# Experts of 129 to 160 tokens as one job: the tokens past 128 in plain float32 on column quarters

## The chip, the cores and the metric

The kernel runs on one core of one Trainium2 chip. The metric is the device time of one execution in microseconds; the kernel before takes 1481.3 us (median of three runs, 1479.83 to 1481.69). The engines are TensorE (PE; its weight loads are listed apart as PEld), VectorE (DVE), ScalarE (ACT), GpSimd (POOL) and SyncE (SP), each with its own instruction stream, ordered among each other by semaphores. Matmuls read SBUF and write PSUM, which has eight banks of 128 partitions by 512 float32.

## The reference

Two encoder layers of width 1024 over 256 tokens, all in float32. Each layer has a token mixer (windowed attention beside a Fourier mixer) and a channel mixer; layer 0 has a dense SwiGLU, layer 1 the expert layer that this change is about:

```
logits = (t @ w_router).astype(jnp.float32)            # 256 tokens, 8 experts
top_vals, top_idx = lax.top_k(logits, TOP_K)           # TOP_K = 2
top_w = jax.nn.softmax(top_vals, axis=-1)
gates = jnp.sum(jax.nn.one_hot(top_idx, N_EXPERTS) * top_w[..., None], axis=1)
for e in range(N_EXPERTS):
    out = out + gates[:, e:e + 1] * swiglu(t, e_gate[e], e_up[e], e_down[e])
# swiglu: (silu(h @ w_gate) * (h @ w_up)) @ w_down, with 1024 x 3584 and 3584 x 1024 weights
```

For the inputs of this case the router gives the eight experts 30, 38, 118, 143, 20, 30, 89 and 44 tokens (512 in all, counted by evaluating the reference).

## The kernel before

Mixer 0, the dense SwiGLU, mixer 1 and the router come first and are outside the change but for the router's bookkeeping. Then every engine runs one loop over **jobs** (`njobs`, read from `jobtab`). A job is one expert with up to 128 of its tokens, and it streams that expert's whole weights once: 42 **granules** of 1 MB (128 partitions by 2048 float32), 28 for gate and up, 14 for down. The 3584 hidden columns are worked in four **strips** (1024, 1024, 1024 and 512 columns; `GU[s]` and `DN[s]` list the granules of a strip). Granules land in 11 slots (five in reused buffers, six in `raw`), in the order in which they are used; SP (L333) issues each load when the slot's former granule has been counted used (`w_used`), across job borders.

A job has one of two forms, chosen by a flag from `jobtab`:

- **small** (up to 64 tokens): plain float32. The tokens (`xF`, 64 columns) are the stationary operand, the granule is streamed as it landed. The gate product goes to partitions 64 to 127 of a bank and the up product to partitions 0 to 63, one after the other in program order, so two halves of the array's columns are in use. 168 matmuls a job; each is two MATMUL instructions in the trace, so 336.
- **large** (65 to 128 tokens): ACT copies each granule to `whi` (fp32r, L971), DVE computes `wlo = granule - whi` (L1265), and PE does three fp32r passes for each of 168 products (`mm3`): 12 MATMUL instructions per granule, 504 in all. `whi` and `wlo` have three slots each (`SPL`), so the split of granule g waits until granule g-3 is used.

An expert with more than 128 tokens gets a second job for the rest, after the eight first ones; its weights are then streamed a second time.

In both forms PE's order (`in_order`, L787 on) is: gate/up of strip 0; `scatter_last` (the former job's result times `selS`, added to `xs` by DVE); gate/up of strip 1; transposes of the activations (`act_T`); down products; and so on; near the end `gather_next` (the next job's tokens, picked from `hs` by `selG`) and the last down products, which cover the copies of the next job's tokens. DVE makes `selG` (`select_tokens`) for the next job and `selS` (`select_slots`) for this one between its `lo` instructions of strip 0.

Of the kernel before, what the change touches and what calls it, by code (L numbers as in the profile page):

```python
# [20 lines left out]
F32 = mybir.dt.float32  # L21
F32R = mybir.dt.float32r
I32 = mybir.dt.int32
ALU = mybir.AluOpType
# [19 lines left out]
NJ = 12  # L44
HALFP = P // 2

GW = 2048
# [33 lines left out]
C_PIDX = C_JOB + NE  # L81
C_FIRST = C_PIDX + 2
C_MORE = C_FIRST + NE
# [10 lines left out]
def build_trunk(nc, x, positions, norm_mix, w_in, q_norm, k_norm, sink, w_fmix, g_attn_out,  # L94
                g_fourier_out, w_out, norm_ffn, ffn_gate, ffn_up, ffn_down, w_router,
                e_gate, e_up, e_down, consts, out):
    with ExitStack() as ctx:
# [44 lines left out]
        cmp2 = pflat[:, 3200:3328].rearrange("p (t a b) -> p t a b", t=TT, a=NE)  # L142
        iota = pflat[:, 3840:3968]

        growrow = pflat[0:1, 0:1024]
# [13 lines left out]

        xT = hT[:].rearrange("p v k s -> p (v k s)")[:, 0:2 * KD * P].rearrange("p (k s v) -> p k s v", k=KD, v=2)  # L160
        xF = zflat[:, 1024:1024 + KD * HALFP].rearrange("p (k s) -> p k s", k=KD)

# [35 lines left out]
        big = cols(NE)  # L198
        over = cols(NE)
        before_ = cols(NE)  # L200
# [4 lines left out]
        sidx = cols(2)  # L205
        assert at[0] <= 640
# [53 lines left out]
        dn, mo = ffn_sems("d_"), ffn_sems("m_")  # L260
        fh_s = sem("first_half_of_strip_in_psum")

        hra_s, hrd_s = sem("router_hT_copied_act"), sem("router_hT_copied_dve")
# [16 lines left out]

        def read_wide(eng, n):

            return eng.value_load(jobtab[0:1, bass.ds(n + NJ, 1)], min_val=0, max_val=1)

# [209 lines left out]
        def _(pe):  # L494
# [321 lines left out]
            def large(n, *around):  # L816
# [44 lines left out]
                in_order(gu, down, act_T, act_ready, *around)  # L861

            def dense():
# [66 lines left out]
            with pe.Fori(0, njobs) as n:  # L930
                wide = read_wide(pe, n)

                def scatter_last():
                    pe.wait_ge(yc_s, n * 2 + 2)
# [11 lines left out]
                with pe.If(wide == 1):  # L946
                    pe.wait_ge(xlo_s, n * 2 + 2)
                    large(n, scatter_last, gather_next, y_free)
                with pe.Else():
                    pe.wait_ge(xlo_s, n * 2 + 2)  # L950
                    small(n, scatter_last, gather_next, y_free)
            pe.wait_ge(yc_s, njobs * 2 + 2)
            pe.wait_ge(gst_s, njobs + 1)
# [4 lines left out]
        def _(act):  # L958
# [237 lines left out]
            def large(n, start):  # L1196
# [25 lines left out]
                for s in range(STRIPS):  # L1222
# [6 lines left out]
                    if s + 1 < STRIPS:  # L1229
                        hi(*range(at_ + (5 if s == 0 else 6), GU[s + 1][-1] + 4))  # L1230

            for i in range(2):
                act.wait_ge(row_s, i + 1)
                copy(rows[:, 2 * i:2 * i + 2, :].rearrange("p a b -> p (a b)"), bank[2 + i][:], rowc_s)
# [3 lines left out]
            with act.Fori(0, njobs) as n:  # L1238
                wide = read_wide(act, n)
# [5 lines left out]
                with act.If(wide == 1):  # L1245
                    large(n, y_last)
                with act.Else():
                    small(n, y_last)
            act.wait_ge(w_used, njobs * JOBG + moe_base)
# [4 lines left out]
        def _(dve):  # L1254
# [232 lines left out]
            def router():  # L1487
# [18 lines left out]
                for c in range(2):  # L1506
# [9 lines left out]

                nc.vector.tensor_copy(sidx, cst[:, C_PIDX:C_PIDX + 2])
                link(nc.vector.tensor_copy(iota, cst[:, C_IOTA:C_IOTA + P]))
# [3 lines left out]
                first_, more, jrow = (cst[:, c:c + NE] for c in (C_FIRST, C_MORE, C_JOB))  # L1522
                nc.vector.tensor_scalar(big, count, float(P), None, ALU.is_gt)
                nc.vector.tensor_scalar(late, place, float(P), None, ALU.is_ge)
# [3 lines left out]
                link(nc.vector.scalar_tensor_tensor(out=shift, in0=before_, scalar=float(P), in1=more,  # L1528
                                                    op0=ALU.mult, op1=ALU.add))
# [16 lines left out]
                nc.vector.tensor_copy(jexp[:, 0:NE], jrow)  # L1546
                nc.vector.tensor_scalar(jexp[:, NJ:NJ + NE], count, float(HALFP), None, ALU.is_gt)
                nc.vector.tensor_scalar(over, count, float(P + HALFP), None, ALU.is_gt)
                link(tt(je, before_.unsqueeze(1).broadcast_to(over4),
                        jrow[:, 0:NJ - NE].unsqueeze(2).broadcast_to(over4), ALU.is_equal))  # L1550
                link(tt(je, je, big.unsqueeze(1).broadcast_to(over4), ALU.mult))
                tt(jc, je, over.unsqueeze(1).broadcast_to(over4), ALU.mult)
                link(tt(je, je, jrow.unsqueeze(1).broadcast_to(over4), ALU.mult))
# [8 lines left out]

            def select_tokens(to, tmp, io, done, step):

                for t in range(TT):
                    m = nc.vector.tensor_scalar(tmp[:, t * P:(t + 1) * P], io, gslot[:, 0, t:t + 1], None, ALU.is_equal)
                step(m)
                for t in range(TT):
                    m = nc.vector.scalar_tensor_tensor(out=to[:, t, :], in0=io, scalar=gslot[:, 1, t:t + 1],
                                                       in1=tmp[:, t * P:(t + 1) * P], op0=ALU.is_equal, op1=ALU.add)  # L1570
                m.then_inc(done, 1)

            def select_slots(to, tmp, idx, done, step):

                for c in range(2):
                    m = nc.vector.scalar_tensor_tensor(out=(tmp, to)[c], in0=rows[:, c, :], scalar=idx,
                                                       in1=rows[:, 2 + c, :], op0=ALU.is_equal, op1=ALU.mult)
                step(m)
                tt(to, to, tmp, ALU.add).then_inc(done, 1)

# [25 lines left out]
            def large(n, scattered, way_back, next_way_in):  # L1606
# [24 lines left out]
                for s in range(STRIPS):  # L1631
# [10 lines left out]
                    if s + 1 < STRIPS:  # L1642
# [6 lines left out]
                        lo(*range(at_ + (7 if s == 0 else 8), GU[s + 1][-1] + 4))  # L1649

            mix(0)
            swiglu(dn, TT, dense_base, dense_base, dense_granule)
# [10 lines left out]
            with dve.Fori(0, njobs) as n:  # L1663
                base_v[0] = n * STEPS
                wide = read_wide(dve, n)

                def scattered(t):

                    for c in range(2):
                        dve.wait_ge(sca_s, n * 4 + 2 * t + c + 1)  # L1670
                        add_x(4 + 2 * t + c, t, c, xadd_s)

                def way_back(idx):

                    select_slots(selS, tmpS, idx, gst_s, link)

                def next_way_in():

                    nc.vector.tensor_scalar(sidx, sidx, float(P), None, ALU.add)
                    link(nc.vector.tensor_scalar(iota, iota, float(P), None, ALU.add))  # L1680
                    select_tokens(selG, tmpS, iota, sel_s, link)

                with dve.If(wide == 1):
                    steps[0] = start_steps
                    large(n, scattered, lambda: way_back(sidx[:, 0:1]), next_way_in)
                    assert steps[0] == start_steps + STEPS
                with dve.Else():
                    steps[0] = start_steps
                    small(n, scattered, lambda: way_back(sidx[:, 1:2]), next_way_in)
                    assert steps[0] == start_steps + STEPS  # L1690
            for t in range(TT):
# [5 lines left out]
def constants():  # L1697
# [25 lines left out]
    c[:, C_PIDX + 1] = p % HALFP  # L1723
    c[:, C_FIRST:C_FIRST + NE] = e * P
    c[:, C_MORE:C_MORE + NE] = (NE - 1 - e) * P
    return c
# [23 lines left out]
```

## Time and profile before

| | before |
|---|---|
| device time, median of 3 (lowest, highest) | 1481.3 us (1479.83, 1481.69) |
| the profiled execution's own time | 1489.43 us |
| its span (first to last instruction) | 1487.6 us |
| mean granted TensorE clock, share of full | 0.977 |
| PE busy | 1365.2 us (92%) |
| DVE busy, ACT busy | 645.4 us (43%), 531.6 us (36%) |
| HBM read | 464.81 MB |

The span covers the profiled execution from its first to its last instruction; busy times are sums of an engine's instructions within it. The jobs run from 479.7 us to the end. PE's busy time counts overlapping matmuls once, and a matmul that streams while another one does is not told apart in it, so the share alone says little of what PE could still take.

### The profile page before, as it was taken

How to read it: one execution, taken by the hardware profiler on the slowest of the kernel's cores; microseconds unless marked ns; L12 is line 12 of the kernel's file. 1: busy time of each engine (PE TensorE's matmuls, PEld its weight loads, DVE VectorE, ACT ScalarE, POOL GpSimd, SP SyncE). 2: the span in 40 equal slices, each digit the busy share in tenths (PEclk: the TensorE clock that was granted, in tenths of full speed). 3: DMA queues.
4: the chain of work that ended last, by engine and by line, in shares of the span. 5: the costliest groups of instructions: out<-in, count | busy, mean ns of one | idle time of the engine just before them, and what ended most of it. 6: DMA issues, size and time to landing. Idle time of an engine off the chain costs nothing.

```text
span 1487.6 us, 16956 instructions
## 1 busy us (share of the span) xinstructions
PE 1365.2 (92%) x6252; PEld 884.3 (59%) x6253; DVE 645.4 (43%) x651; ACT 531.6 (36%) x584; POOL 11.5 (1%) x24
## 2 busy tenths in 40 slices
PE   7999999998987998878999999997988999997977
PEld 5777888887775333326788788533324788533323
DVE  5655544446544200105987888200202898200200
ACT  4654334344442000005677677100002677100000
POOL 0010000000000000000000000000000000000000
PEclk9999999999897999999999999999998999999999
DMA  9276455553035999999997998999999998999996
GB/s 339 94 123 221 177 197 187 182 196 128 1 115 199 376 409 411 413 411 410 412 397 275 386 365 310 361 412 408 412 410 412 412 400 312 361 414 407 412 411 271
DMA packets 125289, 466.60 MB, mean 314 GB/s; under 512 B 7447, under 2 KB 9623, under 8 KB 107192
## 3 DMA queue, kind: packets, MB, share of 16 engines
q1 hardware_dynamic: 124112, 462.63, 80.1%
q0 software_dynamic: 1120, 3.25, 1.6%
q8 instruction: 38, 0.62, 0.2%
q14 instruction: 11, 0.09, 0.0%
q10 hardware_dynamic: 8, 0.00, 0.0%
HBM read 464.81 MB, written 1.05 MB: 313 GB/s over the span
## 4 chain that ended last, share of the span: by engine, by line
PE 72%; DMA 20%; DVE 3%; issue 2%; ACT 2%; SPq 2%; ACTq 0%; DVEq 0%
PE bank L496 69%; DMA raw<-in_e_gate_dram 6%; DMA posT<-in_e_gate_dram 4%; DMA probsT<-in_e_gate_dram 3%; DMA probsT<-in_e_up_dram 2%; DMA raw<-in_e_down_dram 2%; DMA cst<-in_e_gate_dram 2%; SPq L333 2%; DVE wlo L1265 1%; ACT whi L971 1%; PE bank L845 1%; PE bank L800 1%; PE bank L519 1%; DVE hT L1265 0%; PE bank L690 0%
## 5 line engine op out<-in xcount | busy, mean ns | idle before, releaser
L496 PE MATMUL bank<-whi,hT 128*128 128x512 f32 (+1 forms) x1440 | 455.5, 394 | 18.7 <-DVE hT L1265 13.7
L1265 DVE TENSOR_TENSOR wlo<-raw,whi 128x2048 fp32r<-128x2048 f32 (+1 forms) x127 | 287.7, 2274 | 121.9 <-ACT whi L971 121.5
L496 PEld LDWEIGHTS bank<-whi,hT 128*128 128x128 f32 x1440 | 275.4, 193 | 80.2 <-issue 14.5
L496 PE MATMUL bank<-raw,zs 128*64 128x512 f32 x1056 | 291.2, 606 | 34.5 <-DMA probsT<-in_e_gate_dram 13.9
L971 ACT ACTIVATE whi<-raw 128x2048 fp32r<-128x2048 f32 x125 | 239.0, 1918 | 135.2 <-PE bank L496 135.2
L496 PE MATMUL bank<-wlo,hT 128*128 128x512 f32 (+1 forms) x720 | 281.1, 390 | 0.0
L1265 DVE TENSOR_TENSOR probs<-bank,zs 64x512 f32<-64x512 f32 x42 | 27.7, 683 | 520.1 <-PE bank L496 398.9
L496 PEld LDWEIGHTS bank<-raw,zs 128*64 128x64 f32 x1056 | 86.9, 138 | 187.9 <-issue 128.5
L496 PE MATMUL bank<-whi,actT 128*128 128x512 f32 x560 | 178.2, 394 | 0.9 <-DVE actT L1265 0.9
L496 PEld LDWEIGHTS bank<-wlo,hT 128*128 128x128 f32 x720 | 138.9, 193 | 27.1 <-issue 0.7
L496 PE MATMUL bank<-side,zs 128*64 128x512 f32 (+1 forms) x416 | 135.0, 573 | 14.5 <-DMA raw<-in_e_gate_dram 8.7
L1176 ACT ACTIVATE zs<-bank 64x512 f32<-64x512 f32 x42 | 25.0, 594 | 327.0 <-PE bank L496 327.0
L496 PEld LDWEIGHTS bank<-whi,actT 128*128 128x128 f32 x560 | 106.0, 189 | 24.2 <-issue 1.1
L1013 ACT ACTIVATE zs<-bank 128x256 f32<-128x256 f32 (+1 forms) x75 | 30.6, 425 | 231.5 <-PE bank L800 188.1
L496 PE MATMUL bank<-probsT,zs 128*64 128x512 f32 x192 | 97.0, 653 | 15.2 <-issue 8.2
L496 PE MATMUL bank<-wlo,actT 128*128 128x512 f32 x280 | 110.4, 394 | 0.0
L496 PE MATMUL bank<-cst,zs 128*64 128x512 f32 (+1 forms) x224 | 100.8, 594 | 8.8 <-DMA side<-in_e_gate_dram 8.8
L496 PE MATMUL bank<-posT,zs 128*64 128x512 f32 x192 | 91.8, 623 | 6.0 <-DMA cst<-in_e_gate_dram 5.8
L496 PEld LDWEIGHTS bank<-side,zs 128*64 128x64 f32 (+1 forms) x416 | 46.3, 147 | 69.1 <-issue 66.1
L1265 DVE TENSOR_TENSOR wlo<-side,whi 128x2048 fp32r<-128x2048 f32 x24 | 55.0, 2290 | 13.0 <-ACT whi L971 12.9
L496 PEld LDWEIGHTS bank<-wlo,actT 128*128 128x128 f32 x280 | 53.0, 189 | 11.5
L496 PEld LDWEIGHTS bank<-cst,zs 128*64 128x64 f32 (+1 forms) x224 | 31.3, 144 | 44.3 <-issue 44.3
(160 smaller groups left out, 966.9 us busy)
## 6 DMA issues: line engine op xcount, KB each, us to landing
raw<-in_e_down_dram SPq DMA_DIRECT2D x108, 1024.0 KB, 16.9
raw<-in_e_gate_dram SPq DMA_DIRECT2D x45, 1024.0 KB, 17.3
raw<-in_e_up_dram SPq DMA_DIRECT2D x45, 1024.0 KB, 18.0
side<-in_e_gate_dram SPq DMA_DIRECT2D x27, 1024.0 KB, 14.1
side<-in_e_up_dram SPq DMA_DIRECT2D x27, 1024.0 KB, 17.0
probsT<-in_e_up_dram SPq DMA_DIRECT2D x18, 1024.0 KB, 15.4
posT<-in_e_gate_dram SPq DMA_DIRECT2D x18, 1024.0 KB, 15.1
cst<-in_e_up_dram SPq DMA_DIRECT2D x18, 1024.0 KB, 17.1
```

Source lines behind the costliest of these rows:

```text
L333: sp.dma_start(dst, src).then_inc(done, 16)
L496: return nc.tensor.matmul(o, a, b, start=start, stop=stop)
L519: m = nc.tensor.transpose(bank[i][:, k * P:(k + 1) * P], hs[:, t, at_:at_ + P], ident)
L800: m = nc.tensor.transpose(bank[2 + h][:, b * P:(b + 1) * P], down_rows(actg[:, h, :], b), ident)
L845: m = nc.tensor.transpose(bank[6 + h][:, b * P:(b + 1) * P], down_rows(actg[:, h, :], b), ident)
L971: nc.scalar.activation(whi[:, off % SPL, :], src, ACT.Copy).then_inc(hi_ready, count)
L1013: return nc.scalar.activation(o, i, ACT.Copy).then_inc(s, 1)
L1176: nc.scalar.activation(sgate[0:HALFP, h, :], bank[h][HALFP:P, :], ACT.Silu).then_inc(mo.silu, 1)
L1265: return nc.vector.tensor_tensor(o, a, b, op)
```

## The change

Jobs now come in three kinds. Kind 2 (**tailed**) takes an expert of 129 to 160 tokens in one job: its first 128 tokens as a large job does, in three fp32r passes over the split granules, and its last up to 32 tokens (the tail) in plain float32, reading the granules as they landed. The tail's gate/up products go to the four column quarters of bank 6 (`row = (2 * v + h) * QUAR`: up and gate, each in two 512-column halves), its down products to the four quarters of bank 7 (two output halves, each as two partial sums). The tail has its own gather (`selGT`, 16 matmuls), transposes (16), activation (ACT and DVE on 64 partitions) and scatter (`selST`, 4 matmuls of 64 rows into banks 2, 3, 6 and 7, added to `xs` by DVE at the job's end). Only an expert of more than 160 tokens still gets a second job.

What differs in the order of a tailed job's PE stream: the tail's gather and `scatter_last` stand ahead of strip 0, `act_T(0)` follows `gu(0)` at once, and PE waits for `mo.lo` between the two halves of `gather_next`. Slots of an expert are now 256 apart (`SLOTS`), `select_tokens` makes `selGT` too in every job and in the router, and the branch on the kind is nested: kind 0, else kind 1, else kind 2; the other kinds raise the tail's semaphores at once.

```diff
+QUAR = P // 4
+FULL, SLOTS = P + QUAR, 2 * P
+TAIL_PE, TAIL_ACT, TAIL_DVE = 10, 10, 4
...
+            def tailed(n, scatter_last, gather_next, y_free):
...
+                def gu_main(s, q, v):
+
+                    i = GU[s][q] + v
+                    pe.wait_ge(lo_ready, base + i + 1)
+                    ks = 2 if s < 3 else 4
+                    for h in range(HALVES[s]):
+                        for kk in range(ks):
+                            k = ks * q + kk
+                            m = mm3(bank[2 * (1 - v) + h][:], xT[:, k, :, 0], xT[:, k, :, 1],
+                                    *block_of(i % SPL, kk * HALVES[s] + h), k == 0, k == KD - 1)
...
+                def gu_tail(s, q):
+
+                    w = [wait_landed(n, GU[s][q] + v) for v in range(2)]
+                    ks = 2 if s < 3 else 4
+                    for kk in range(ks):
+                        k = ks * q + kk
+                        for v in range(2):
+                            for h in range(HALVES[s]):
+                                at_ = kk * 512 * HALVES[s] + h * 512
+                                row = (2 * v + h) * QUAR
+                                m = mm(bank[6][row:row + QUAR, :], xtail[:, k, :], w[v][:, at_:at_ + 512],
+                                       k == 0, k == KD - 1)
+                    return m
+
+                def gu(s):
+
+                    if s == 0:
+                        pe.wait_ge(xlo_s, n * 2 + 2)
+                        pe.wait_ge(ta_s, n * TAIL_ACT + 1)
+                    gu_main(s, 0, 0)
+                    if s == 0:
+                        y_free()
+                    else:
+                        pe.wait_ge(ta_s, n * TAIL_ACT + 2 * s + 1)
+                    gu_tail(s, 0).then_inc(w_used, 1)
+                    if s:
+                        pe.wait_ge(mo.lo, n * CHUNKS + 2 * s)
+                    gu_main(s, 0, 1).then_inc(w_used, 1)
+                    for q in range(1, len(GU[s])):
+                        m = gu_tail(s, q)
+                        if q == len(GU[s]) - 1:
+                            m.then_inc(tp_s, 1)
+                        for v in range(2):
+                            gu_main(s, q, v).then_inc(w_used, 1)
...
+                def down_tail(s, d):
+
+                    i = DN[s][d]
+                    w = wait_landed(n, i)
+                    pe.wait_ge(ta_s, n * TAIL_ACT + 2 * s + 3)
+                    col = (d // 2) * QUAR
+                    for c in range(2):
+                        for kk in range(2):
+                            row = (2 * c + kk) * QUAR
+                            m = mm(bank[7][row:row + QUAR, :], actFT[:, 2 * (d % 2) + kk, col:col + QUAR],
+                                   w[:, (2 * kk + c) * 512:(2 * kk + c + 1) * 512], i == DN[0][0], i == JOBG - 1)
+                    return m
...
+                for k in range(KD):
+                    for t in range(TT):
+                        m = mm(bank[2][:, k * QUAR:(k + 1) * QUAR], hs[:, t, k * P:(k + 1) * P], selGT[:, t, :],
+                               t == 0, t == TT - 1)
+                m.then_inc(tp_s, 1)
+                scatter_last()
+                gu(0)
+                act_T(0)
+                for s in range(1, STRIPS):
+                    gu(s)
+                    for d in range(4):
+                        down_tail(s - 1, d)
+                        down_main(s - 1, d)
+                    act_T(s)
+                gather_next(0)
+                pe.wait_ge(mo.lo, n * CHUNKS + CHUNKS)
+                gather_next(1)
+                for d in range(2):
+                    m = down_tail(STRIPS - 1, d)
+                m.then_inc(tp_s, 1)
+                for d in range(2):
+                    down_main(STRIPS - 1, d)
+                pe.wait_ge(ta_s, n * TAIL_ACT + TAIL_ACT)
+                for t in range(TT):
+                    for c in range(2):
+                        rows_ = slice(c * HALFP, (c + 1) * HALFP)
+                        mm(bank[(2, 3, 6, 7)[2 * t + c]][:], selST[rows_, t * P:(t + 1) * P], ytail[rows_, :],
+                           True, True).then_inc(tsc_s, 1)
...
# ACT, tailed: before the strips, and the silu of a strip
+                hi(0)
+                for half in range(2):
+                    x_hi(n, half)
+                act.wait_ge(tp_s, n * TAIL_PE + 1)
+                copy(xtail.rearrange("p k s -> p (k s)"), bank[2][:, 0:KD * QUAR], ta_s)
+                start()
+                hi(1)
...
+                    nc.scalar.activation(sgT[0:rows_, :], bank[6][HALFP:HALFP + rows_, :], ACT.Silu).then_inc(ta_s, 1)
...
# router, DVE
-                nc.vector.tensor_scalar(big, count, float(P), None, ALU.is_gt)
+                nc.vector.tensor_scalar(big, count, float(FULL), None, ALU.is_gt)
...
+                link(nc.vector.tensor_scalar(gslotT, gslot, float(P), None, ALU.subtract))
-                select_tokens(selG, tmpS, iota, sel_s, link)
+                select_tokens(link)
...
+            def select_tokens(step):
+
+                for t in range(TT):
+                    nc.vector.tensor_scalar(tmpS[:, t * P:(t + 1) * P], iota, gslot[:, 0, t:t + 1], None, ALU.is_equal)
+                    m = nc.vector.tensor_scalar(tmpGT[:, t * QUAR:(t + 1) * QUAR], iota[:, 0:QUAR], gslotT[:, 0, t:t + 1],
+                                                None, ALU.is_equal)
```

## Rows read from the trace of the kernel before

**Rows 1.** The page: engines in 40 slices, and the costliest groups.

```profile
DMA  9276455553035999999997998999999998999996
...
L1176 ACT ACTIVATE zs<-bank 64x512 f32<-64x512 f32 x42 | 25.0, 594 | 327.0 <-PE bank L496 327.0
```

**Rows 2.** Windows, a job each: length, busy us of PE, PEld, DVE, ACT, POOL; clock, DMA, GB/s.

```profile
565.40:672.40 107.00, 87.63 (x406) 33.60 (x406) 9.81 (x20) 8.70 (x18) 0.00 (x0) 1.00 1.02 411
672.40:803.30 130.90, 127.33 (x567) 102.58 (x566) 108.12 (x70) 89.05 (x60) 0.00 (x0) 0.99 0.97 383
803.30:930.90 127.60, 127.44 (x575) 104.77 (x574) 110.02 (x72) 89.38 (x60) 0.00 (x0) 1.00 0.92 346
```

**Rows 3.** Chain of waits from 450 us on: start us, us, what.

```profile
874.05 33.39 PE bank L496 x144
...
1095.56 21.78 DMA probsT<-in_e_gate_dram
```

**Rows 4.** Timeline of PE, the eighth and ninth job's granule 39.

```profile
1362.11 1.08 PE L496 MATMUL bank<-raw,zs 128*64 128x512 f32 x4 [0.55 <-DMA raw<-in_e_down_dram]
...
1469.07 1.94 PE L496 MATMUL bank<-raw,zs 128*64 128x512 f32 x8 [0.54 <-DMA raw<-in_e_down_dram]
```

**Rows 5.** Timeline of PE in a small job.

```profile
485.20 0.59 PE L496 MATMUL bank<-cst,zs 128*64 128x512 f32 x1
485.22 0.59 PE L496 MATMUL bank<-side,zs 128*64 128x512 f32 x1
485.63 0.59 PE L496 MATMUL bank<-cst,zs 128*64 128x512 f32 x1
```

**Rows 6.** Timeline of PE, ACT and DVE around the end of the fourth job's strip 0.

```profile
834.75 3.59 PE L496 MATMUL bank<-probs 128*128 128x512 f32 x8
...
832.14 1.92 ACT L971 ACTIVATE whi<-raw 128x2048 fp32r<-128x2048 f32 x1 [0.88 <-PE bank L496]
833.97 0.58 ACT L1208 ACTIVATE probs<-bank 128x512 f32<-128x512 f32 x1
834.95 0.60 ACT L1208 ACTIVATE probs<-bank 128x512 f32<-128x512 f32 x1 [0.40 <-PE bank L496]
...
834.09 2.29 DVE L1265 TENSOR_TENSOR wlo<-raw,whi 128x2048 fp32r<-128x2048 f32 x1 [0.51 <-ACT whi L971]
836.30 1.28 DVE L1265 TENSOR_TENSOR probs<-bank,probs 128x512 f32<-128x512 f32 x2
```

**Rows 7.** Timeline of PE where it goes from full array to halves and back.

```profile
939.73 0.40 PE L496 MATMUL bank<-whi,actT 128*128 128x512 f32 x1
940.06 0.64 PE L496 MATMUL bank<-probsT,zs 128*64 128x512 f32 x1
940.54 0.59 PE L496 MATMUL bank<-probsT,zs 128*64 128x512 f32 x1
...
952.99 1.03 PE L496 MATMUL bank<-raw,zs 128*64 128x512 f32 x4
953.94 3.70 PE L496 MATMUL bank<-probs 128*128 128x512 f32 x8
957.57 1.94 PE L496 MATMUL bank<-raw,zs 128*64 128x512 f32 x8
```

**Rows 8.** Timeline of PE: transposes in a large job; a gather.

```profile
843.77 1.11 PE L845 MATMUL bank<-cst,probs 128*128 128x128 f32 x8
...
1364.57 3.74 PE L496 MATMUL bank<-probs,hs 128*128 128x128 f32 x32
```

**Rows 9.** Timeline of ACT and PE at the end of the last job.

```profile
1471.72 0.38 ACT L1013 ACTIVATE zs<-bank 128x256 f32<-128x256 f32 x1 [8.21 <-PE bank L800]
1478.89 1.09 ACT L1013 ACTIVATE probs<-bank 128x512 f32<-128x512 f32 x2 [6.78 <-PE bank L496]
...
1480.11 3.70 PE L496 MATMUL bank<-probs 128*128 128x512 f32 x8 [1.27 <-ACT probs L1013]
```

**Rows 10.** Timeline of PE in the third job.

```profile
731.43 0.51 PE L496 MATMUL bank<-whi,hT 128*128 128x512 f32 x1 [0.17 <-DVE wlo L1265]
```

More of the change, by code:

```diff
@@ L81 @@
 C_PIDX = C_JOB + NE
-C_FIRST = C_PIDX + 2
+C_FIRST = C_PIDX + 3
 C_MORE = C_FIRST + NE
@@ L204, in build_trunk @@
         jexp = cols(2 * NJ + 1)
-        sidx = cols(2)
+        sidx = cols(3)
+        gslotT = cols(2 * TT, 2, TT)
         assert at[0] <= 640
@@ L944, in y_free @@
                     pe.wait_ge(xadd_s, n * 4 + 4)
[L946 to L949, printed above, removed]
+                with pe.If(kind == 0):
                     pe.wait_ge(xlo_s, n * 2 + 2)
                     small(n, scatter_last, gather_next, y_free)
+                    no_tail()
+                with pe.Else():
+                    tail_added()
+                    with pe.If(kind == 1):
+                        pe.wait_ge(xlo_s, n * 2 + 2)
+                        large(n, scatter_last, gather_next, y_free)
+                        no_tail()
+                    with pe.Else():
+                        tailed(n, scatter_last, gather_next, y_free)
             pe.wait_ge(yc_s, njobs * 2 + 2)
@@ L1230, in large, with tailed, hi, silu @@
                         hi(*range(at_ + (5 if s == 0 else 6), GU[s + 1][-1] + 4))
+            def tailed(n, start):
+                base = n * JOBG + moe_base
+                def hi(*granules):
+                    for i in granules:
+                        split_hi(base + i, i, job_granule(n, i))
+                def silu(s):
+                    rows_ = HALVES[s] * QUAR
+                    act.wait_ge(tp_s, n * TAIL_PE + 2 * s + 2)
+                    nc.scalar.activation(sgT[0:rows_, :], bank[6][HALFP:HALFP + rows_, :], ACT.Silu).then_inc(ta_s, 1)
+                    for h in range(HALVES[s]):
+                        strip_done(n, s, h)
+                        nc.scalar.activation(actg[:, h, :], bank[h][:], ACT.Silu).then_inc(mo.silu, 1)
+                def actT(s):
+                    for h in range(HALVES[s]):
+                        act.wait_ge(mo.T, n * CHUNKS + 2 * s + h + 1)
+                        nc.scalar.activation(actThi[:, h].rearrange("p b s -> p (b s)"), bank[h if s < 3 else 1][:],
+                                             ACT.Copy).then_inc(mo.hi, 1)
+                    act.wait_ge(tp_s, n * TAIL_PE + 2 * s + 3)
+                    copy(actFT, bank[6][:].rearrange("p (b s) -> p b s", b=4)[:, :, 0:HALFP], ta_s)
+                hi(0)
[5 more added lines that the diff above has]
+                hi(1)
+                for s in range(STRIPS):
+                    at_ = GU[s][-1] + 2
+                    done = at_ + (3 if s == 0 else 6)
+                    if s == 0:
+                        hi(*range(2, at_ + 2))
+                    silu(s)
+                    hi(*range(at_ + 2, min(done, JOBG)))
+                    actT(s)
+                    if s + 1 < STRIPS:
+                        hi(*range(done, GU[s + 1][-1] + 4))
+                act.wait_ge(tp_s, n * TAIL_PE + TAIL_PE)
+                copy(ytail, bank[7][:], ta_s)
             for i in range(2):
@@ L1238, in _ @@
             with act.Fori(0, njobs) as n:
-                wide = read_wide(act, n)
+                kind = read_kind(act, n)
                 def y_last():
@@ L1243, in y_last @@
                     y_copy()
-                with act.If(wide == 1):
-                    large(n, y_last)
+                with act.If(kind == 0):
+                    small(n, y_last)
+                    act.sem_inc(ta_s, TAIL_ACT)
                 with act.Else():
-                    small(n, y_last)
+                    with act.If(kind == 1):
+                        large(n, y_last)
+                        act.sem_inc(ta_s, TAIL_ACT)
+                    with act.Else():
+                        tailed(n, y_last)
             act.wait_ge(w_used, njobs * JOBG + moe_base)
@@ L1551, in router @@
                 link(tt(je, je, big.unsqueeze(1).broadcast_to(over4), ALU.mult))
+                nc.vector.scalar_tensor_tensor(out=jexp[:, NJ:NJ + NE], in0=count, scalar=float(HALFP), in1=tailed_,
+                                               op0=ALU.is_gt, op1=ALU.add)
                 tt(jc, je, over.unsqueeze(1).broadcast_to(over4), ALU.mult)
@@ L1664, in _ @@
                 base_v[0] = n * STEPS
-                wide = read_wide(dve, n)
+                kind = read_kind(dve, n)
                 def scattered(t):
```

158 lines of the change are left out of this document (129 added, 29 removed).

## The prediction

> **What bounds the kernel now.** I read the page's slices first, then a window per job, then the chain, then single timelines. In the slices nearly every DMA digit from the fourteenth on is a 9 [rows 1]: that is the expert layer. The silu group of the small form has 42 instructions, seven to a job [rows 1], so six of the jobs are small; nine windows lie between the gathers, so three are large. That fits the router's counts 30, 38, 118, 143, 20, 30, 89, 44: jobs small, small, large, large, small, small, large, small, and a ninth, small, for the 15 tokens that the expert of 143 has past 128. The windows part the two forms. The second job (small) takes 107.0 us with the DMA share full at 411 GB/s: 42 granules of 1.049 MB are 44.0 MB, and 44.0 / 0.411 is 107.1 us. The third and fourth (large) take 130.9 and 127.6 us; in the fourth PE is busy 127.44 of 127.60 us while the DMA falls to 346 GB/s, so its loads wait for slots [rows 2]. The chain says the same: inside the fourth job it stays on PE (33.39 us for 144 instructions, 0.232 us each), inside a small one it lies on landings [rows 3]. Small jobs are bound by the stream, large ones by PE, and a large job ends with all 11 slots full or in flight.
>
> **What goes.** The ninth job. It streams the whole 44 MB again at the stream's speed. The same point of two neighbouring small jobs gives its price: granule 39 of the eighth job releases PE at 1362.11, that of the ninth at 1469.07 [rows 4], 106.96 us apart. What follows granule 39 is the same tail of transposes, gather, last down products and scatter in both. So 107.0 us go.
>
> **What comes, all in the fourth job.** PE is its bound and has no idle time there [rows 2], so what PE gets adds in full; nothing is won back by the DMA, as the slots are full at the job's end before and after.
>
> 1. Tail products: 14 granule pairs of 8 and 14 down granules of 4, 168 matmuls, 336 instructions, as many as a whole small job has. Two of them on different halves start 0.02 us apart, and the next pair comes 0.43 us after the first (485.20, 485.22, 485.63) [rows 5]: 0.43 is the price of one instruction on its columns, and halves share it wholly. Four quarters at once are not in this trace. Both ends: all four share it, 336 / 4 x 0.43 = 36.1 us; none share it, 336 x 0.43 = 144.5 us. I take 36.1, because the nearest row shows sharing without loss.
> 2. Going from full array to quarters and back: 27 excursions (14 in gate/up, 13 in down). From 939.73 the next start is due at 939.96 and comes at 940.06, and the first pair then takes 0.48 for 0.43; on the way back the pair before 953.94 started at 953.42 and 953.85 was due, and the full-array scatter's eight at 0.43 end at 957.38 where the halves start at 957.57 [rows 7]. That is 0.15 in, and 0.1 to 0.2 out; 27 x 0.35 = 9.5 us (bounds 4 and 19, that is nearly hidden and twice as dear).
> 3. The tail's gather: 32 instructions. The gather of 128 columns has 32 in 3.74 us [rows 8]; with 32 moving columns only the weight loads stay as large. 3.4 us (1.7 to 3.7).
> 4. Ahead of strip 0 PE now waits: for the copy of the tail's tokens (0.38) and behind it on ACT the two copies of the last job's result (1.09), which PE's scatter needs; from the last job, copies to scatter is 1480.11 - 1478.89 = 1.22 [rows 9]. With the semaphore steps 1.7 us. Before, strip 0 lay over these copies.
> 5. DVE does `lo` of granule 1 (2.29) and only then the four adds; PE has 2.8 us of gate/up until it waits for them: 0.5 us (0 to 1.5).
> 6. The transposes of strip 0 now follow at once. In the fourth job PE ended strip 0 at 834.75; ACT had `hi` of granule 9 until 834.06, then silu, and DVE had `lo` of it from 834.09, and both products from 836.30 to 837.58 [rows 6]. Before, scatter and gate/up of strip 1 lay over that. With the tail's product (0.7) in front, the first transposes start near 837.7: 2.9 us of idle PE. From strip 1 on the down products (four times 2.8 us and their tails) lie between, and I count nothing.
> 7. Tail transposes: 16 at 1.11 / 8 [rows 8], with the overlap 1.9 us. The wait between the gather's halves: 0.3.
> 8. The tail's scatter: 8 instructions of 64 rows. 3.4 us one after another, 1.7 if the row halves share the array, which no row shows; 2.6 with 0.3 of switching. Its copy of `ytail` lies under 5.6 us of last down products (24 x 0.232), and the next job's token copies under it and the scatter.
>
> ACT and DVE get some 5 and 7 us of instructions where they have 89 and 110 us in a job that grows to 187 [rows 2], so they don't become the bound; each split has the pair's 7.4 us of PE where it had 5.6. Sum: 36.1 + 9.5 + 3.4 + 1.7 + 0.5 + 2.9 + 1.9 + 0.3 + 2.9 = 59.2 us.
>
> The Trainium skill bears on items 1 and 2. "TensorEngine Tiling (Array Packing)", Key Properties, says that a change of tiling mode drains TensorE; the 0.1 to 0.2 us in item 2 agree, and there is such a switch twice per excursion, so this is the rule that speaks against the change. "TensorE: Matmul & The Clock Gate", Measured speedup vs the span model, gives three column tiles 2.38 times the speed of one; at that efficiency item 1 would be, as an estimate from this page, about 45 us instead of 36.1. The halves of this trace lose nothing, so the sum stays.
>
> **Elsewhere.** `select_tokens` has four more instructions and the router one more. In the router they stand ahead of the gather that leads to the jobs: 0.6 us. In the third job PE already waits 0.17 us for DVE behind them [rows 10], and the seventh has the same order: 0.5 us each. Nested branches and larger code in eight jobs: 0.4. Together 2.0 us (0 to 5).
>
> **Sum.** -107.0 + 59.2 + 2.0 = -45.8 us. The profiled execution (1489.43 us, 1.8 of it outside the span) would come to 1443.6. It ran 8.1 us over the median of the runs, 0.5%, which the difference doesn't feel; from the median 1481.3 the forecast is **1435.5 us**.
>
> **Rivals.**
> - *Only two quarters run at a time* (say, a pair of moving streams is all that is read at once). The halves of a small job show two and never more. Item 1 is then 168 x 0.43 = 72.2, and the time 1435.5 + 36.1 = 1471.6: faster still, by 0.7%.
> - *Slower: the quarters serialize.* Place: the 28 groups of tail products in the fourth job, price 0.43 us an instruction, 144.5 us, which gives 1435.5 + 108.4 = 1543.9. Against it: the halves share now, in the same type and with the same kind of operands [rows 5]. It decides from (107.0 - 2.0 - 23.1) / 336 = 0.244 us an instruction; the small job's pace, 0.215, is only just below this.
> - *The splits fall behind*: ACT and DVE serve the tail between `hi` and `lo`, and PE waits at granules. Each strip could lose about what strip 0 does, 3 us or so, and the weight loads of four quarters could come one after the other, pacing a round at 0.55 instead of 0.43: 10 us. 1445 to 1460. Against it: 7.4 us a pair for 5.6 of work.
> - *No expert in 129 to 160*, so that nothing but bookkeeping changes, 1483. The count of 143 and the nine windows [rows 2] speak against it.
>
> **How the numbers follow.** The forecast has 0.70, late splits or slower rounds 0.10, two at a time 0.12, serial 0.06, no tailed expert 0.01, and 0.01 for less than all I know. A change within 0.2%, 3 us, can't be told from none here. Faster: 0.70 + 0.10 + 0.12 + 0.01, less 0.01 for switches that would eat up the gain of two at a time, 0.92; same 0.02 (that 0.01 and the case without a tailed expert); slower 0.06. Range: the low end takes items 2, 3 and 8 at their lower bounds and nothing elsewhere (5.5 + 1.7 + 0.9 + 2, some 10 us): 1425. The high end takes rounds at 0.55 (10) and switches at twice the price (9.5), with 5 us of waits: 1460. Two at a time and serial stay outside.
>
> **What would show it.** The after profile should have eight jobs, 44 MB less read, and a fourth job of 183 to 190 us; four tail matmuls should start within 0.1 us of each other and the next four 0.43 us later; PE should idle near 3 us ahead of the first transposes, and full-array matmuls should follow a tail group within 0.2 us. I am wrong if rounds of four take 0.86 us or more, if the fourth job passes 200 us, or if the eight other windows move by more than 1 us each.

## The result and the profile after

The changed kernel takes 1496.5 us (median of four runs, 1495.8 to 1504.4) against 1481.5 us for the kernel before on the same chip: a ratio of 1.011, 95% interval 1.0085 to 1.0134. It is slower by 15 us, where I had forecast 45.8 us less. The page of its profile says that the work did go:

```profile
span 1494.5 us, 16813 instructions
PE 1341.4 (90%) x6240; PEld 867.2 (58%) x6241; DVE 647.6 (43%) x680; ACT 527.1 (35%) x576; POOL 11.4 (1%) x24
q8 instruction: 53, 0.87, 0.3%
q14 instruction: 83, 0.68, 0.1%
HBM read 420.77 MB, written 1.05 MB: 282 GB/s over the span
```

It reads 44.0 MB less, as a job less must, and PE is busy 24 us less. Changed too are the DMA queues that bring instructions: 53 and 83 packets, where the page of the kernel before has 38 on q8 and 11 on q14. I had read past that part of the page.

The windows from gather to gather, one a job (length; busy PE, PEld, DVE, ACT, POOL; clock, DMA share, GB/s), show where the time is, and answer to [rows 2]:

```profile
559.94:670.81 110.87, 92.41 (x406) 34.85 (x405) 10.42 (x24) 8.49 (x18) 0.00 (x0) 0.94 1.02 410
670.81:813.75 142.94, 127.54 (x566) 102.75 (x565) 108.70 (x74) 89.09 (x60) 0.00 (x0) 0.95 0.91 342
813.75:1018.62 204.87, 187.32 (x943) 122.51 (x941) 115.74 (x83) 93.31 (x69) 0.00 (x0) 0.93 0.62 219
1018.62:1120.59 101.97, 94.79 (x438) 38.14 (x437) 13.60 (x29) 9.40 (x20) 0.00 (x0) 0.97 0.94 370
...
1232.29:1376.02 143.73, 128.26 (x566) 103.22 (x565) 108.69 (x74) 89.10 (x60) 0.00 (x0) 0.94 0.89 337
```

The tailed job, the third row, is 77 us longer than the fourth job of before (127.6), where I had 59. But the two large jobs, in which the change alters almost nothing, are longer by 12.0 and 11.7 us (130.9 and 132.1 before), with PE's matmuls the same and PE, in the third job, as busy (127.5 against 127.3 us): they wait. So do small ones, by 4 to 5 us. The chain of waits of the changed kernel names the place (start us, us, what):

```profile
671.33 5.14 issue
676.53 0.06 ACTq L1433
676.59 5.53 issue
...
682.81 4.12 issue
...
822.99 13.30 issue
...
1385.26 7.14 issue
```

"issue" is time in which an engine waited for nothing that the profile shows. Pieces of 3 us and more stand only at the borders of jobs, and between them lie single instructions of ACT's sequencer (ACTq), the part of the engine that runs loops, branches and register instructions. On ACT and PE, at the border from the second job (small) to the third (large), it looks like this, in the changed kernel and, for ACT, in the kernel before:

```profile
687.18 1.91 ACT L1120 ACTIVATE whi<-probsT 128x2048 fp32r<-128x2048 f32 x1 [15.78 <-issue]
692.75 0.79 PE L511 MATMUL bank<-whi,hT 128*128 128x512 f32 x1 [14.61 <-DVE hT L1465]
```

```profile
677.53 1.91 ACT L971 ACTIVATE whi<-probsT 128x2048 fp32r<-128x2048 f32 x1 [4.57 <-DMA probsT<-in_e_up_dram]
```

The granule had landed at 678.8, 8.4 us earlier; ACT comes to it 15.8 us after its last instruction, in three pieces of 4.1 to 5.5 us. By the lines of the sequencer's instructions between them these are three jumps: from the end of the small body past the others, back to the loop's head, and over the small body to the large one. Before, ACT's wait there was 4.6 us and for a landing, and PE's 3.4.

Code moves while they wait. These are the instruction queues of the changed kernel at this border (668 to 694 us), then at the next, from the large to the tailed job (815 to 840 us):

```profile
q14 instruction: 9, 0.07, 0.8%
```

```profile
q8 instruction: 7, 0.11, 2.5%
q14 instruction: 10, 0.08, 1.4%
```

The kernel before moves no instruction packet between 668 and 694 us, and none between 795 and 935, a stretch with its border between two large jobs and the whole second one.

### The profile page after: what moved, and what is told of

It is laid out like the page before. It is cut to its first block, busy times and chain, and to the rows that moved or that the text cites. A ratio compares the mean times of both kernels' runs of the same rounds, so it can differ in the third digit from the quotient of the medians.

```text
span 1494.5 us, 16813 instructions
## 1 busy us (share of the span) xinstructions
PE 1341.4 (90%) x6240; PEld 867.2 (58%) x6241; DVE 647.6 (43%) x680; ACT 527.1 (35%) x576; POOL 11.4 (1%) x24
## 4 chain that ended last, share of the span: by engine, by line
PE 73%; DMA 15%; issue 5%; DVE 3%; ACT 2%; SPq 2%; ACTq 0%; DVEq 0%
PE bank L511 70%; DMA raw<-in_e_down_dram 10%; DMA raw<-in_e_gate_dram 5%; SPq L348 2%; DVE wlo L1465 1%; ACT whi L1120 1%; PE bank L815 1%; PE bank L534 1%; DVE hT L1465 0%; PE bank L860 0%; PE bank L705 0%; ACT hT L1158 0%; PE bank L936 0%; PE bank L653 0%; ACT probs L1219 0%
## 5 line engine op out<-in xcount | busy, mean ns | idle before, releaser
L511 PE MATMUL bank<-raw,zs 128*64 128x512 f32 (+1 forms) x1056 | 273.3, 609 | 29.6 <-DMA raw<-in_e_down_dram 11.9
L1465 DVE TENSOR_TENSOR probs<-bank,zs 64x512 f32<-64x512 f32 x35 | 23.1, 683 | 424.6 <-PE bank L511 323.9
L511 PEld LDWEIGHTS bank<-raw,zs 128*64 128x64 f32 (+1 forms) x1056 | 78.3, 134 | 170.1 <-issue 120.2
L511 PE MATMUL bank<-side,zs 128*64 128x512 f32 (+2 forms) x416 | 125.2, 574 | 7.8 <-DMA raw<-in_e_gate_dram 2.9
L511 PE MATMUL bank<-probsT,zs 128*64 128x512 f32 (+1 forms) x192 | 97.5, 685 | 26.2 <-ACT zs L1162 14.5
L511 PE MATMUL bank<-cst,zs 128*64 128x512 f32 (+2 forms) x224 | 95.6, 594 | 2.9 <-DMA side<-in_e_gate_dram 2.9
L511 PE MATMUL bank<-posT,zs 128*64 128x512 f32 (+1 forms) x192 | 90.5, 645 | 2.3 <-DMA cst<-in_e_gate_dram 1.9
L511 PEld LDWEIGHTS bank<-side,zs 128*64 128x64 f32 (+2 forms) x416 | 42.4, 144 | 56.5 <-issue 54.1
L1465 DVE TENSOR_TENSOR wlo<-probsT,whi 128x2048 fp32r<-128x2048 f32 x12 | 27.5, 2292 | 83.0 <-ACT whi L1120 83.0
L1120 ACT ACTIVATE whi<-side 128x2048 fp32r<-128x2048 f32 x24 | 46.0, 1917 | 40.9 <-PE bank L511 40.9
```

Source lines behind the costliest of these rows:

```text
L511: return nc.tensor.matmul(o, a, b, start=start, stop=stop)
L1120: nc.scalar.activation(whi[:, off % SPL, :], src, ACT.Copy).then_inc(hi_ready, count)
L1465: return nc.vector.tensor_tensor(o, a, b, op)
```

## The experiments

**Theory A**: the loss is instruction supply. The loop's three bodies don't fit what the engines hold of their streams any more, and jumps past bodies wait for the code to be fetched again. **Theory B**: the tailed job itself is dearer than I made it. Nine kernels tell them apart, each beside the kernel before on the same chip (1484 to 1485 us; medians, but for the one with light loads, which has one run of each).

**Never tailed, all three streams.** Nine jobs as before; the third body is there and never entered.

```diff
-FULL, SLOTS = P + QUAR, 2 * P
+FULL, SLOTS = P, 2 * P
...
-                nc.vector.tensor_scalar(tailed_, count, float(P), None, ALU.is_gt)
+                nc.vector.tensor_scalar(tailed_, count, 4096.0, None, ALU.is_gt)
```

> The changed kernel with thresholds at which no expert is tailed: nine jobs as before, the tailed body stands in all three instruction streams and is never entered. Theory A (the loss is instruction supply: a loop of three bodies and two nested branches makes PE, ACT and DVE wait at every job's border, 3 to 14 us each in the profile of the changed kernel): some 45 us over the kernel before, 1515 to 1535 us. Theory B (the loss lies in the tailed job, whose cost I priced too low, and code that isn't run costs next to nothing): 1483 to 1486 us.

Measured: 1549.7 us, ratio 1.043 (1.0389 to 1.0468). Code that isn't run costs 65 us in nine jobs. Theory B alone is out; A had it 15 us too low.

**The loops written out.** PE, ACT and DVE run this input's jobs one after the other with no loop and no branch, for the kernel before and for the changed one. Neither is a general kernel. PE's loop of the changed kernel, where `KINDS` is 0, 0, 1, 2, 0, 0, 1, 0:

```diff
-            with pe.Fori(0, njobs) as n:
-                kind = read_kind(pe, n)
+            for n in range(8):
+                kind = KINDS[n]
...
-                with pe.If(kind == 0):
+                if kind == 0:
```

> The kernel before with the loops of PE, ACT and DVE over the jobs written out for this input's nine jobs (small, small, large, large, small, small, large, small, small), no branch and no loop on these engines. Theory A: the borders of before lose little, so 1470 to 1481 us. Theory B: the same as before.

> The changed kernel with the loops of PE, ACT and DVE written out for this input's eight jobs (small, small, large, tailed, small, small, large, small), no branch and no loop on these engines. Against the written-out kernel before it gives the sum of my prediction without branches. Theory A: 40 to 50 us below the written-out kernel before, 1425 to 1440 us. Theory B: the loss stays, 10 to 15 us above the written-out kernel before.

Measured: before written out 1484.6 us, ratio 0.999 (0.997 to 1.0013); changed written out 1441.0 us, ratio 0.970 (0.967 to 0.973). Both lie above the ranges of theory A, by 4 and 1 us. Between the two lie 43.6 us; my sum had 45.8. So the price of the tail was right within a few us, and before, loop and branch cost nothing that can be measured (the interval allows 4 us either way). The windows of the changed kernel written out (columns as above):

```profile
667.52:800.01 132.49, 128.34 (x566) 103.27 (x565) 108.69 (x74) 89.19 (x60) 0.00 (x0) 0.97 0.97 379
800.01:988.54 188.53, 184.25 (x942) 119.50 (x941) 115.83 (x83) 93.43 (x69) 0.00 (x0) 0.97 0.68 237
988.54:1087.73 99.19, 93.28 (x438) 37.64 (x437) 13.46 (x29) 9.30 (x20) 0.00 (x0) 0.98 0.95 378
```

The tailed job takes 188.5 us, 60.9 over the fourth job of before [rows 2]. The same job is 16.3 us longer in the changed kernel, the third 10.5 us. Over all windows it is 55 us, as between the two spans (1494.5 and 1439.4).

**Whose stream.** Never tailed again, with the third body only in PE's stream, or only in those of ACT and DVE (the others have the inner branch and `tailed` taken out).

> Never tailed, the third body only in PE's stream; ACT and DVE have two bodies and one branch. By the uncut kernel's profile ACT's 13.7 to 15.8 us gaps set the borders into large jobs (two from small, one from large) and PE's own gaps those into small jobs (7 us twice, 4 to 5 us four times, of which the weight stream hides none or all). If each engine pays for its own stream alone: 15 to 40 us over before, 1500 to 1525 us. If PE's stream is all: 1545 to 1550. If it is nothing: 1484.

> Never tailed, the third body only in the streams of ACT and DVE; PE has two bodies and one branch. If each engine pays for its own stream alone: the three borders into large jobs cost 8 to 12 us each, those into small jobs little: 1510 to 1525 us. If PE's stream is all: 1484.

Measured: PE's alone 1510.6 us, ratio 1.017 (1.0146 to 1.0198); ACT's and DVE's alone 1536.4 us, ratio 1.036 (1.0329 to 1.0394). Neither is all of it: the streams of PE and of ACT and DVE each cost something by themselves; the second of the two times lay above its range. Windows of the second to the fifth job (small, large, large, small), first with PE's stream long, then with those of ACT and DVE:

```profile
560.22:667.37 107.15, 89.22 (x407) 34.19 (x405) 10.41 (x24) 8.69 (x18) 0.00 (x0) 0.97 1.02 411
667.37:798.89 131.52, 127.34 (x567) 102.53 (x565) 108.72 (x74) 89.11 (x60) 0.00 (x0) 0.99 0.97 381
798.89:942.99 144.10, 129.77 (x575) 106.36 (x573) 110.74 (x76) 89.58 (x60) 0.00 (x0) 0.95 0.83 307
942.99:1045.05 102.06, 90.59 (x415) 36.76 (x413) 12.24 (x26) 8.90 (x18) 0.00 (x0) 0.95 0.95 376
```

```profile
559.92:670.81 110.89, 92.33 (x407) 34.65 (x405) 10.43 (x24) 8.47 (x18) 0.00 (x0) 0.94 1.02 410
670.81:813.70 142.89, 127.46 (x566) 102.65 (x565) 108.69 (x74) 89.09 (x60) 0.00 (x0) 0.95 0.90 341
813.70:953.49 139.79, 129.51 (x574) 106.00 (x573) 110.55 (x76) 89.30 (x60) 0.00 (x0) 0.96 0.86 317
953.49:1051.73 98.24, 89.66 (x415) 37.25 (x413) 12.26 (x26) 8.80 (x18) 0.00 (x0) 0.98 0.99 393
```

Before had 107.0, 130.9, 127.6 and 97.1 there. PE's late code shows in the third and fourth rows (16.5 and 5.0 us), that is at the borders out of a large job, where PE is the bound and nothing lies over the wait; at the borders out of a small job it hides under the weight stream or under the wait for the tokens. ACT's and DVE's late code shows out of small jobs too (3.9 and 12.0 us), as PE needs ACT's copies of the next tokens before it can start. Of the 12.2 us in their third row 10.0 are there with no long stream at all, as the next experiment shows. The packets of queue q14 (83 in the changed kernel) are 93 with the long streams of ACT and DVE and 11 with PE's: they carry the code of ACT and DVE, in packets of 8 KB (0.68 MB in 83). Those of q8 are 52 with PE's long stream and 46 with the other two, so they carry PE's code, 16 KB each (0.87 MB in 53).

**Length or branches.** Never tailed, nested branches kept, the third body cut to its semaphore increments on all engines.

> The kernel whose tailed body is never entered, with that body cut down to its semaphore increments on all three engines; the nested branches and everything else stay. Theory A1 (what costs is the length of the code that is jumped over and refilled): the 65 us of the uncut kernel go, 1482 to 1492 us. Theory A2 (the number of branches costs, whatever lies between): 1530 to 1550 us, as the uncut one.

Measured: 1499.6 us, ratio 1.010 (1.0059 to 1.0144). Of the 65 us 50 go with the length of a body that is never run. The other 15 stay, and my range (1482 to 1492) missed them; 10.0 of them lie in the fourth job's window (137.6 us). Here the small body stands ahead of the large one, unlike in the kernel before, and PE idles between two large jobs:

```profile
816.87 0.79 PE L511 MATMUL bank<-whi,hT 128*128 128x512 f32 x1 [7.23 <-issue]
```

The kernel before has no wait of PE there, and its PE stream is of nearly the same length. PE's nested branch is not the cause of the extra code that moves: the kernel with the long streams of ACT and DVE has no such branch on PE and the small body first, and it moves the same 46 packets of q8 as this one, where the kernel before has 38.

Taken from this kernel on, the parts add up: 15.6 us over before with no third body, 10.9 more with PE's (1510.6), 36.7 more with ACT's and DVE's (1536.4), together 63 for the 65 us with all three. More of the loss is ACT's and DVE's than PE's.

**What a jump waits for.** Never tailed, with a quarter of each granule loaded and the rest of the job weights left out, so that its output is not the layer's. (One constant of the attention mask differs too, -3e4 for -3e38, which changes no instruction.)

```diff
-                    load(job_slot(i), src, slot_landed[i % NSLOT])
+                    load(job_slot(i)[:, 0:512], src[:, 0:1, 0:512], slot_landed[i % NSLOT])
```

> The kernel whose tailed body is never entered, with three quarters of the expert weights left out of the loads (each granule brings 128 x 512 of its 128 x 2048 values, 256 KB for 1 MB; the products run over what lies in the slots), so that the DMA engines idle most of each job. It asks why a jump takes some 5 us. Theory C (the fetch of code queues behind the weight packets): ACT's gap ahead of a large job, 15.7 us with full loads, falls to 4 to 8 us. Theory D (a fetch takes its time whatever else moves): the gap stays at 14 to 16 us.

One run: 1435.9 us, beside one of 1484.4 before. The wait of ACT ahead of the third job, and its three pieces in the chain:

```profile
654.15 1.91 ACT L1120 ACTIVATE whi<-probsT 128x2048 fp32r<-128x2048 f32 x1 [8.74 <-issue]
```

```profile
645.36 2.89 issue
...
648.36 2.89 issue
...
651.95 1.95 issue
```

8.7 us for the 15.8 of the never tailed kernel with full loads: between the two theories, just above the range of the first. A jump of ACT takes 2 to 3 us beside a quarter of the loads, and some 2.5 us more beside all of them; what it would take beside none was not run. PE's wait between two large jobs fell only from 13.4 to 10.5.

**Two bodies.** A general kernel as the changed one. Large and tailed jobs share the tailed body, and each tail part stands in a small If of its own, on all three engines.

```diff
                     for q in range(1, len(GU[s])):
-                        m = gu_tail(s, q)
-                        if q == len(GU[s]) - 1:
-                            m.then_inc(tp_s, 1)
+                        with pe.If(kind == 2):
+                            m = gu_tail(s, q)
+                            if q == len(GU[s]) - 1:
+                                m.then_inc(tp_s, 1)
...
                 with pe.If(kind == 0):
                     ...
                 with pe.Else():
                     tail_added()
-                    with pe.If(kind == 1):
...
-                        large(n, scatter_last, gather_next, y_free)
...
-                    with pe.Else():
-                        tailed(n, scatter_last, gather_next, y_free)
+                    tailed(n, kind, scatter_last, gather_next, y_free)
```

> General as the changed kernel, but large and tailed share one body: it is the tailed body, and each tail part in it stands in an If of its own that jumps over at most some 70 instructions. Two bodies and one outer branch as before; large jobs take the tailed order (scatter ahead of strip 0, transposes right after it), some 5 us more each. Theory A: most of the waits at the borders go, 1445 to 1470 us. Theory B: the tailed job is as dear as it was and the large ones get dearer: 1500 to 1510 us.

Measured: 1460.5 us, ratio 0.9845 (0.9813 to 0.9878): 24 us faster than the kernel before and, by the two ratios, some 39 faster than the changed one. Its windows of the third to the fifth job, and PE's wait ahead of the tailed one:

```profile
667.04:799.59 132.55, 126.92 (x566) 101.74 (x565) 109.79 (x77) 89.32 (x60) 0.00 (x0) 1.00 0.97 379
799.59:997.95 198.36, 185.19 (x942) 120.99 (x941) 115.59 (x83) 93.25 (x69) 0.00 (x0) 0.96 0.64 226
997.95:1102.22 104.27, 96.02 (x438) 38.51 (x437) 13.61 (x29) 9.42 (x20) 0.00 (x0) 0.95 0.92 362
```

```profile
817.97 1.27 PE L511 MATMUL bank<-probs,hs 128*128 128x32 f32 x5 [8.92 <-issue]
```

The large job is back at 132.6 us, where the written-out kernel has 132.5, so the small branches and the tailed order cost it next to nothing; I had given the order 5 us. Its span is 16.0 us over the written-out kernel's (1455.4 and 1439.4), and that lies at the borders out of the large body: 9.8 us in the tailed job's window and 5.1 in the next.

**The large body first.** The same two bodies in the other order, `with pe.If(kind != 0)` ahead.

> The kernel of two bodies with the large and tailed body ahead of the small one. If the distance back to the loop's head counts (theory A1), the border from the large into the tailed job, 8.9 us of idle PE with the small body first, closes, and so does the one from the tailed into the small job; what then comes late lies at the borders out of small jobs, where the weight stream covers it: 1445 to 1455 us. If the order is nothing: 1460 us.

Measured: 1473.1 us, ratio 0.9935 (0.9912 to 0.9959), by the ratios 13 us slower than with the small body first; neither of the two expected times came. My rule of the distance to the loop's head is wrong: PE's wait ahead of the tailed job did fall from 8.9 to 6.7 us, but that after it rose from 4.1 to 10.0 and that after the other large job from 2.2 to 7.4.

## Why the prediction was wrong

The step that failed is the term "nested branches and larger code in eight jobs: 0.4", which had no row behind it. It is worth 55 us: the changed kernel against the same work written out, by span and by windows. What it left out is that the three bodies no longer stay in the engines between jobs, so that PE, ACT and DVE wait for code at the borders. The rivals had no case for it, so neither had the range; the slower rival (quarters that serialize, 1543.9) was about the tail products, which behaved.

The trace of the kernel before held a sign. PE has two waits of this kind, ahead of the sixth and of the ninth job (both small); three packets of q8 move around the first of them (1030 to 1042 us). They cost nothing there, as the stream of weights bounds these jobs: their windows are within 0.2 us of the written-out kernel's.

```profile
1039.46 1.09 PE L496 MATMUL bank<-probsT,zs 128*64 128x512 f32 x1 [4.14 <-issue]
```

The Trainium skill has the rule that I should have weighed. "Runtime: NRT & Kernel Launch", Instruction fetch mechanics, says that engines refill their instruction store in sequence by DMA, and that a taken branch to a target outside the store's current window waits for a fetch. This trace agrees: waits of 4.1 to 5.6 us per jump of ACT, and instruction packets that move at those borders.

The same section of the Trainium skill gives PE's store as 128 KiB, which is 2048 instructions, that of most other engines as 32 KiB, which is 512, and the window as two pages of 256. Against this the counts: PE's small and large bodies, weight loads counted, have 808 and 1144 matmul instructions; the trace lists 39 and 75 more for waits, registers and branches in a small and a large job. That is 2066 together, at the edge of 2048 and not clearly inside it; the tailed body adds 1928 and its waits, so the three have more than 4000. For PE the size fits, but the window doesn't: the kernel before goes back over its large body of some 1200 instructions without a packet. For ACT the size doesn't fit: its three bodies are some 340 instructions (47, 138 and 153 in a small, a large and the tailed job), under 512, and yet they are fetched again at each border. Its two bodies of before, 178, are not. Here the measurement decides: what ACT kept lies between 178 and 340 instructions.

The other steps, by the kernels that test them:

- *What goes (107.0)*: held. The kernel reads 44.0 MB less, and the ninth job's window is 107.0 us in the written-out kernel before.
- *Tail products (36.1)*: held. Four instructions on the four quarters start within 0.02 us, and the next four 0.45 us after them, then 0.43. The timeline of PE in the written-out kernel, a group of 16 of a gate/up pair:

```profile
872.74 0.62 PE L512 MATMUL bank<-posT,zs 128*32 128x512 f32 x2
872.75 0.62 PE L512 MATMUL bank<-cst,zs 128*32 128x512 f32 x2
873.19 0.60 PE L512 MATMUL bank<-posT,zs 128*32 128x512 f32 x2
873.20 0.60 PE L512 MATMUL bank<-cst,zs 128*32 128x512 f32 x2
...
874.59 0.51 PE L512 MATMUL bank<-whi,hT 128*128 128x512 f32 x1
874.93 0.40 PE L512 MATMUL bank<-wlo,hT 128*128 128x512 f32 x1
```

- *Switching (9.5)*: held. From the last full-array start, 872.41, to 874.59 is 2.18 us. Less 0.23 for that matmul and 1.72 for four rounds there remain 0.23. The next start is due 0.23 later and comes 0.34 later, which is 0.11 more: 0.34 for 0.35.
- *The waits ahead of strip 0 (1.7 + 0.5)*: 1.5 us of wait as forecast, but the scatter after it ran at half the clock:

```profile
814.24 6.71 PE L512 MATMUL bank<-probs 128*128 128x512 f32 x8 [1.50 <-issue]
820.38 0.79 PE L512 MATMUL bank<-whi,hT 128*128 128x512 f32 x1
```

```profile
814.24:820.38 6.14, 6.14 (x9) 2.50 (x9) 4.14 (x4) 3.49 (x2) 0.00 (x0) 0.50 0.75 308
```

  6.1 us for the eight, 3.4 in the last job of before. The granted clock in this stretch is 0.50, the lower of its two levels (1.2 GHz for 2.4), and an instruction takes 0.86 us for 0.43; I had no term for it, 2.7 us. The further wait for DVE's `lo` (0.5) did not come.
- *The end of strip 0 (2.9)*: held. PE idles 2.8 us until the products are there; ahead of them stand the hi and the lo of the next strip's granule (1.92 and 2.29) and the tail's product (0.68), as I had read from [rows 6]. What I had not: the transposes behind this wait run near the lower clock too (0.55 granted), 1.9 us for the 0.95 of a later strip.

```profile
848.81 1.92 ACT L1121 ACTIVATE whi<-raw 128x2048 fp32r<-128x2048 f32 x1 [2.93 <-PE bank L512]
850.76 2.29 DVE L1466 TENSOR_TENSOR wlo<-raw,whi 128x2048 fp32r<-128x2048 f32 x1 [2.55 <-ACT whi L1121]
852.97 0.68 DVE L1466 TENSOR_TENSOR zs<-bank,zs 64x512 f32<-64x512 f32 x1
854.29 1.94 PE L937 MATMUL bank<-cst,probs 128*128 128x128 f32 x8 [2.78 <-DVE probs L1466]
```

- *The tail's gather (3.4)*: 3.65 us written out; 7.0 us in the changed kernel, where it follows 13.3 us of idle PE and runs at the lower clock (0.50 granted from 836.29 to 843.34). The waits for code cost a second time so. The two, written out first:

```profile
809.09 3.65 PE L512 MATMUL bank<-probs,hs 128*128 128x32 f32 x32
```

```profile
836.29 7.04 PE L511 MATMUL bank<-probs,hs 128*128 128x32 f32 x32 [13.30 <-issue]
```

- *The tail's transposes (1.9)*: 2.3 us, the first four of them behind the wait at strip 0.
- *The tail's scatter (2.6 + 0.3)*: 999.77 to 1001.68, 1.9 us for eight that start in pairs 0.01 us apart, so the two row halves do share the array:

```profile
999.77 1.99 PE L512 MATMUL bank<-zs 64*128 64x512 f32 x8
1001.68 0.64 PE L512 MATMUL bank<-probsT,zs 128*64 128x512 f32 x1
```

- *Elsewhere, without the branches (1.6)*: the third and seventh job's windows are 132.5 and 131.4 us written out, for 131.0 and 131.8 in the written-out kernel before: 1.1 us together where I had 1.0.

The windows go from gather to gather, so a part of the tail, its last two granules and its scatter, lies in the window after the tailed job's. Between the two written-out kernels the two windows grow by 60.9 and 1.5 us, 62.4 against my 59.2. Of the 3.2 us the slow scatter is 2.7 and the transposes 1.4 (1.0 and 0.4), less 1.0 at the tail's scatter, 0.5 for the wait that did not come, and small things that nearly cancel; about half a microsecond is left open.

What stays open is which jumps wait. Two large jobs in a row pass without a wait in the kernel before (large body first), and with 7.2 us where the small body is first and the stream hardly longer; and the order that I expected to be better with two bodies was worse. That these waits are for code is read from the packets that move at them and from the lengths that bring them; which part of its stream an engine still holds at a jump is not shown. Also not shown is why light loads take half of ACT's wait away and only 2.9 us of PE's 13.4.

## What to carry to other kernels

A loop of long bodies can stand near an edge of instruction supply: a further body, even one that is never entered, can cost more than the work that it saves. Count the instructions of each engine's stream between a branch and its targets, look at the instruction queues in the page's part 3 and at "issue" at the borders of jobs, and price each jump that has to fetch at 4 to 5.5 us with the DMA engines full, the figure of this kernel. Look in the trace of before for such waits where they still cost nothing. Here it paid to put a rare case into the common body as short Ifs rather than beside it as a body of its own.

## What the runs showed of the hardware

Code that was never executed made a kernel 65 us slower, 7 us a job. ACT's loop of 178 instructions was not fetched again from job to job, one of some 340 was. ACT's three jumps at one border took 15.8 us beside full weight loads and 8.7 us beside a quarter of them. Four float32 matmuls on four column quarters ran at the time of one (0.43 us an instruction, 1.72 us for 16), with the array's switch costing 0.34 us a group; matmuls of 64 rows on two row halves shared it as well. A wait of 1.5 us on PE was followed by eight instructions at half the clock (0.50 granted, 0.86 us each for 0.43).
